# Hybrid attention and convolution layer on eight cores: first chunk's gated rows moved a stage later, and small work of the last stages placed anew

**Trace summary.** One profiled execution on the slowest core, in us unless ns is written; L12 is line 12 of the kernel. 1 busy time (PEld: TensorE's weight loads), 2 busy tenths in 40 slices (PEclk: granted clock), 3 DMA queues, 4 the chain that ended last, 5 costly groups with the idle time before them and its releaser, 6 DMA issues.

```text
span 1100.9 us, 17497 instructions; the slowest of 8 cores (1084.4 to 1100.9 us)
## 1 busy us (share of the span) xinstructions
PE 1024.8 (93%) x5260; PEld 495.0 (45%) x5362; DVE 624.7 (57%) x969; ACT 520.3 (47%) x693; POOL 159.9 (15%) x193
## 2 busy tenths in 40 slices
PE   4988989999999999989888989999999999999995
PEld 2444545454444454754333434444444444444442
DVE  2785355444442345886944646565656565656587
ACT  5534356576766768657982432222222222222143
POOL 1111033011300202743421200000000000000023
PEclk9999999999999999999999999999999999999998
DMA  8968244243412216413388653121212121312034
GB/s 281 313 203 260 65 133 126 77 117 91 125 49 55 67 30 167 119 46 117 101 277 168 166 131 107 48 101 53 97 57 97 57 96 58 93 62 77 1 126 180
DMA packets 74985, 126.41 MB, mean 115 GB/s; under 512 B 24048, under 2 KB 41072, under 8 KB 74352
## 3 DMA queue, kind: packets, MB, share of 16 engines
q1 hardware_dynamic: 57712, 121.05, 35.7%
q10 hardware_dynamic: 17184, 4.25, 2.5%
HBM read 103.65 MB, written 17.37 MB: 110 GB/s over the span
## 4 chain that ended last, share of the span: by engine, by line
PE 76%; DMA 6%; issue 5%; DVE 5%; ACT 3%; SPq 2%; POOL 2%; ACTq 0%; DVEq 0%; POOLq 0%
PE ps_JB L743 19%; PE ps_SA L762 18%; PE ps_SA L584 10%; PE ps_JB L645 9%; PE ps_OB L607 7%; PE ps_JB L640 3%; PE ps_SA L726 3%; DMA sb_BIG<-sb_BIG 2%; ACT sb_BIG L851 2%; PE ps_JB L607 2%; DMA sb_BIG<-w_in 1%; DMA q_scratch<-sb_BIG 1%; DVE sb_BIG L1284 1%; PE ps_SA L640 1%; PE ps_TB L618 1%
## 5 line engine op out<-in xcount | busy, mean ns | idle before, releaser
L851 ACT ACTIVATE sb_BIG<-ps_SA 128x1024 bf16<-128x1024 f32 (+1 forms) x288 | 278.9, 998 | 89.3 <-PE ps_SA L584 66.3
L743 PE MATMUL ps_JB<-sb_BIG 128*128 128x512 bf16 x1002 | 227.2, 381 | 4.9 <-ACT sb_BIG L896 3.8
L762 PE MATMUL ps_SA<-sb_BIG 128*128 128x512 bf16 x1005 | 226.3, 379 | 4.6 <-DVE sb_BIG L1284 1.8
L896 ACT ACTIVATE sb_BIG<-ps_JB 128x512 f32<-128x512 f32 x128 | 76.0, 596 | 296.0 <-PE ps_JB L743 291.8
L1284 DVE TENSOR_TENSOR sb_BIG<-ps_SA,sb_BIG 128x1024 f32<-128x1024 f32 x128 | 156.6, 1224 | 53.6 <-PE ps_SA L762 53.4
L584 PE MATMUL ps_SA<-sb_BIG 80*128 80x512 bf16 (+3 forms) x640 | 175.3, 355 | 11.7 <-ACT sb_BIG L851 9.5
L743 PEld LDWEIGHTS ps_JB<-sb_BIG 128*128 128x128 bf16 x1024 | 100.4, 98 | 126.4 <-issue 7.1
L762 PEld LDWEIGHTS ps_SA<-sb_BIG 128*128 128x128 bf16 x1024 | 96.7, 98 | 128.9 <-issue 23.4
L1234 DVE TENSOR_TENSOR sb_BIG<-sb_BIG 128x512 bf16<-128x512 f32 x128 | 88.3, 691 | 115.8 <-ACT sb_BIG L896 115.7
L645 PE MATMUL ps_JB<-sb_BIG 128*128 128x512 bf16 x526 | 132.1, 382 | 7.1 <-DVE sb_BIG L1148 3.2
L607 PE MATMUL ps_OB<-sb_BIG 128*128 128x512 bf16 (+3 forms) x493 | 129.1, 349 | 6.5 <-DVE sb_BIG L1186 5.0
(11 more groups left out here) (132 smaller groups left out, 965.7 us busy)
## 6 DMA issues: line engine op xcount, KB each, us to landing
sb_BIG<-w_m SPq DMA_DIRECT2D x32, 1024.0 KB, 6.1
sb_BIG<-x_loc SPq DMA_DIRECT2D x48, 512.0 KB, 6.3
sb_BIG<-w_in SPq DMA_DIRECT2D x10, 1024.0 KB, 13.3
y<-sb_BIG SPq DMA_DIRECT2D x15, 512.0 KB, 2.6
sb_BIG<-r_scratch SPq DMA_DIRECT2D x16, 256.0 KB, 4.2
sb_BIG<-k_scratch SPq DMA_DIRECT2D x8, 512.0 KB, 5.6
sb_BIG<-wtap SPq DMA_DIRECT2D x8, 512.0 KB, 4.6
sb_BIG<-w_out SPq DMA_DIRECT2D x8, 512.0 KB, 5.6
```

Of the source, the lines that this page charges most:

```text
L743: ins = pe.matmul(JB[ft % 2][:], lhsT=W1B[fb % 2][:, k, ft * 128:(ft + 1) * 128], rhs=HN[:, k, 512 * tc:512 * (tc + 1)], start=(k == 0), s ...
L762: ins = pe.matmul(SA[ti % 2][:, half * 512:(half + 1) * 512], lhsT=FF[:, ii % 2, ft, 128 * ti:128 * (ti + 1)], rhs=W2B[:, fb % 2, ft, half ...
L851: a_exp.on(act.activation(out=PTb[:, wi % 3, 0:w], in_=SA[wi % 2][:, 0:w], func=AF.Exp, scale=0.125))
L896: a_rl.on(act.activation(out=rl[:, ft % 2, :], in_=JB[ft % 2][:], func=AF.Relu))
```

**Timings so far.**

- time, median of 3 runs: 1104.71 us (1100.92 to 1188.86)
- profiled execution, its time: 1102.57 us
- profiled execution, span of the slowest core: 1100.9 us
- span of the other cores: 1084.4 to 1098.7 us
- TensorE busy: 1024.8 us (93%)
- VectorE busy: 624.7 us (57%)
- ScalarE busy: 520.3 us (47%)
- GpSimd busy: 159.9 us (15%)
- mean granted TensorE clock, slowest core: 0.986
- HBM read, written: 103.65 MB, 17.37 MB

**Reference program.**

```python
xn = rms_norm(h, g_mix_norm[l])
proj = xn @ w_in[l]                                  # 1024 -> 2560
q, k, v, u = split(proj)                             # 512, 512, 512, 1024
attn = moba_attention(rope(q), rope(k), v)           # own block + 3 selected blocks of 256, 8 heads x 64
a, gte = split(u + b_glu)
conv = a * sigmoid(gte)                              # gated rows
conv = swish(layer_norm(causal_depthwise_conv31(conv) + b_dw))
h = h + concat([attn, conv]) @ w_out[l]
hn = rms_norm(h, g_mlp_norm[l])
h = h + square(relu(hn @ w_mlp_in[l])) @ w_mlp_out[l]   # 1024 -> 4096 -> 1024
return rms_norm(h, g_final)
```

**Change tried.** The eight "g" and "a" jobs of chunk 0 go from the opening into the slots of chunk 0's attention, with the conversion of the two weight groups that they use; all four key jobs of the next tile go into the opening. The division "fin" is placed head by head in four slots in place of one. The squares for the LayerNorm go from GpSimd to ScalarE, in two halves, and the sums get other slots. Four row loads of the residual and the order of ReLU, squaring and norms around the first MLP block are changed. A small activation runs at ScalarE's start.

```diff
             if c == 0:
-                parts = [kinds[k] for k in ("Vo", "Ko", "Vn", "Kn", "Q", "G")]
+                parts, late = [kinds[k] for k in ("Vo", "Ko", "Vn", "Kn", "Q")], kinds["G"]
+            elif c == 1:
+                parts = [kinds["Ko"], kinds["Vo"][:2], late, kinds["Vo"][2:], kinds["Kn"], kinds["Q"], kinds["Vn"], kinds["G"]]
...
-            jobs = [job for job in JOBS if job[0] in (po, pn)] + ...
-            G = [[] if job in ((2, "K", 0), (2, "K", 1)) else [("jp", job_no[job]), ("job", job_no[job])] for job in jobs] + [[]]
+            late = [job for job in JOBS if c == 1 and job[0] == 1 and job[1] in "ga"]
+            ahead = [(2, "K", i) for i in range(4)]
+            jobs = [job for job in JOBS if (job[0] in (po, pn) or job in late) and job not in ahead] + ...
+            G = [[("jp", job_no[job]), ("job", job_no[job])] for job in jobs] + [[]]
+            if c == 1:
+                for n, j in enumerate(range(j0, j0 + 4)):
+                    G[6 + n].append(("sq", j))
+                    G[8 + n].insert(0, ("sc", j))
+                    if x_next(j) is not None:
+                        G[9 + n].append(("ldx", x_next(j)))
+                    G[10 + n // 2].append(("tr", j))
+                for g in range(2):
+                    G[g] = [("cw", 3 + g, 0), ("cw", 3 + g, 1)] + G[g]
...
# end of the opening slot (before: "g" and "a" jobs between gate and the end, ldw 3 and 4 and cw 3 and 4 earlier)
+            job_half(0, 2, "K", 0), ("gate", 0), ("mx", 0, 0), ("bw", 0), ("qr", 0), ("mx", 0, 1), ("mx", 0, 2), ("mx", 0, 3), ("sel", 0), ("von", 0),
+            job_half(1, 2, "K", 0), job_half(0, 2, "K", 1), job_half(1, 2, "K", 1), ("bt", 0), ("br", 0), job_half(0, 2, "K", 2), job_half(1, 2, "K", 2),
+            job_half(0, 2, "K", 3), job_half(1, 2, "K", 3), ("ldw", 3, 0), ("ldw", 3, 1), ("ldx", 12), ("ldw", 4, 0), ("ldw", 4, 1),
+            ("ldx", 13), ("cs", 3), ("ldx", 14), ("ldx", 15), ("ldx", 16),
...
-            for kind, k in zip(("den", "rec", "rw", "bc", "fin") if m < 7 else ("den",), lag):
+            for kind, k in zip(("den", "rec", "rw", "bc") if m < 7 else ("den",), lag):
                 slots[e + k][1].insert(0, (kind, m))
+            for q in range(4 if m < 7 else 0):
+                slots[e + lag[4] + q][1].insert(0, ("fin", m, q))
...
-                at(s_[2] + 1, ("s1", u // 4), ("sqy", u // 4))
-                at(s_[2] + 6, ("s2", u // 4))
+                at(s_[2] + 1, ("sqy", u // 4, 0))
+                at(s_[2] + 2, ("sqy", u // 4, 1))
+                at(14 + (3 * u + 5) * 40 // 48 + 1 if u < 15 else s_[2] + 1, ("s1", u // 4))
+                at(14 + (3 * u + 11) * 40 // 48 + 1 if u < 15 else s_[2] + 4, ("s2", u // 4))
...
-        at(120, ("h1", 10), ("h1", 11), ("h1", 12), ("h1", 13))
+        at(120, ("h1", 10), ("h1", 11))
...
-                return "a" if item[1] < 8 and item[1] % 2 == 0 else "v"
+                return "a" if item[1] < 8 and item[1] % 2 == 0 or 9 <= item[1] < 12 else "v"
...
# ScalarE
+                elif kind == "sqy":
+                    a_sqy.on(act.activation(out=sq[:, cols], in_=yv[:, ct].rearrange("p b c -> p (b c)")[:, cols], func=AF.Square))
...
+            act.activation(out=warm[:], in_=ident[:, 0:1], func=AF.Square)
...
             for i in range(16):
+                if i == 13:
+                    up_act(0, [0])
                 if i + 2 < 16:
                     rms_act(i + 2, i + 2)
+                if i == 13:
+                    up_act(0, [1])
+                turn_hn(i)
                 if i == 14:
-                    up_act(0)
-                turn_hn(i)
+                    up_act(0, [2, 3])
...
# VectorE
+                if i == 14:
+                    up_dve(0, [0, 1])
                 if i + 1 < 16:
                     scale_hn(i + 1)
...
                 if i == 14:
-                    up_dve(0)
+                    up_dve(0, [2, 3])
...
# SyncE, after the last slot
             write_rc(7)
             spread_rc(7)
-            for i in range(14, 16):
+            for i in range(12, 16):
+                sp.wait_ge(v_h1.h, i - 8)
                 load_h1(i)
```

More of the change, by code:

```diff
@@ L95, in build_program @@
         mhalf1 = sb("mhalf1", [128, 1])
+        warm = sb("warm", [128, 1])
         st4 = sb("st4", [128, 3, 4])
@@ L279, in build_program @@
         d_cvc, v_bz, p_bd, v_bd, v_hc, t_cv = sem("d_cvc"), sem("v_bz"), sem("p_bd"), sem("v_bd"), sem("v_hc"), sem("t_cv")
-        p_sqy, v_s1, v_s2, t_mom = sem("p_sqy"), sem("v_s1"), sem("v_s2"), sem("t_mom")
+        a_sqy, v_s1, v_s2, t_mom = sem("a_sqy"), sem("v_s1"), sem("v_s2"), sem("t_mom")
         v_lnm, p_lnr, v_ln, a_th, v_cv = sem("v_lnm"), sem("p_lnr"), sem("v_ln"), sem("a_th"), sem("v_cv")
@@ L354, in stage_groups @@
             po, pn = 2 * c, 2 * c + 1
-            jobs = [job for job in JOBS if job[0] in (po, pn)] + ([job for job in JOBS if job[1] == "h"] if c == 3 else [])
-            G = [[] if job in ((2, "K", 0), (2, "K", 1)) else [("jp", job_no[job]), ("job", job_no[job])] for job in jobs] + [[]]
+            late = [job for job in JOBS if c == 1 and job[0] == 1 and job[1] in "ga"]
+            ahead = [(2, "K", i) for i in range(4)]
+            jobs = [job for job in JOBS if (job[0] in (po, pn) or job in late) and job not in ahead] + ([job for job in JOBS if job[1] == "h"] if c == 3 else [])
+            G = [[("jp", job_no[job]), ("job", job_no[job])] for job in jobs] + [[]]
             j0 = 8 * c + 4
+            if c == 1:
[7 more added lines that the diff above has]
+                    G[g] = [("cw", 3 + g, 0), ("cw", 3 + g, 1)] + G[g]
             for n, j in enumerate(range(j0, min(j0 + 8, NT))):
+                if c == 1 and n < 4:
+                    continue
                 g, lag = (n, 1) if n < 4 else (len(jobs) - 10 + 2 * (n - 4), 2)
@@ L403, in build_program @@
             job_half(0, 1, "V", 2), ("tr", 7), job_half(1, 1, "V", 2), ("sc", 9), job_half(0, 1, "V", 3), job_half(1, 1, "V", 3),
-            ("cw", 2, 0), ("ldw", 3, 0), job_half(0, 1, "K", 0), ("kw", 0), job_half(1, 1, "K", 0), ("ldw", 3, 1), job_half(0, 1, "K", 1),
-            ("ldw", 4, 0), job_half(1, 1, "K", 1), job_half(0, 1, "K", 2), ("ldw", 4, 1), job_half(1, 1, "K", 2), job_half(0, 1, "K", 3),
-            ("ldx", 10), ("cw", 2, 1), ("kw", 1), ("ldx", 11), job_half(1, 1, "K", 3), ("tr", 8), ("cw", 3, 0), job_half(0, 1, "Q", 0),
@@ L407, in build_program @@
[L407 to L415, removed]
+            ("cw", 2, 0), ("ldx", 10), job_half(0, 1, "K", 0), ("kw", 0), job_half(1, 1, "K", 0), ("ldx", 11), job_half(0, 1, "K", 1),
@@ new lines, in build_program @@
+            job_half(1, 1, "K", 1), ("tr", 8), job_half(0, 1, "K", 2), ("cw", 2, 1), ("sq", 10), job_half(1, 1, "K", 2), job_half(0, 1, "K", 3),
+            ("sc", 10), ("kw", 1), job_half(1, 1, "K", 3), ("tr", 9), ("cs", 2), ("sq", 11), job_half(0, 1, "Q", 0), job_half(1, 1, "Q", 0),
+            job_half(0, 1, "Q", 1), ("oh",), job_half(1, 1, "Q", 1), ("sc", 11), ("tr", 10), ("kw", 2), job_half(0, 1, "Q", 2),
+            job_half(1, 1, "Q", 2), ("km", 0), job_half(0, 1, "Q", 3), job_half(1, 1, "Q", 3), ("tr", 11), ("ka", 0), ("ka", 1),
@@ L416, in build_program @@
         ]))
-        slots.append((None, [job_half(n, 2, "K", i) for i in range(2) for n in range(2)]))
+        slots.append((None, []))
         A_SLOTS = len(slots)
@@ L510, in build_program @@
                 if kind == "jp":
-                    b = ("J0", "J1", "S0", "S1", "S2", "S3")[n_job % 6] if si < A_SLOTS - 1 else ("J0", "J1")[n_job % 2]
+                    b = ("J0", "J1", "S0", "S1", "S2", "S3")[n_job % 6] if si < A_SLOTS else ("J0", "J1")[n_job % 2]
                     n_job += 1
@@ L828, in piece @@
                         a_hg.on(act.activation(out=sg[:, 0:256], in_=b[:, 256:512], func=AF.Tanh, bias=bg_half[:, idx:idx + 1], scale=0.5))
+                elif kind == "sqy":
+                    ct, half = item[1:]
+                    cols = slice(1024 * half, 1024 * half + 1024)
+                    wait_read(act, ("cv", 4 * ct + 3))
+                    if ct >= 1:
+                        act.wait_ge(v_s2.h, ct)
+                    a_sqy.on(act.activation(out=sq[:, cols], in_=yv[:, ct].rearrange("p b c -> p (b c)")[:, cols], func=AF.Square))
                 elif kind == "th":
@@ L844, in _ @@
             d_vecs.on(act.dma_start(out=vecs[:], in_=vecs_d), 16)
+            act.wait_ge(d_ident.h, 16)
+            act.activation(out=warm[:], in_=ident[:, 0:1], func=AF.Square)
             for si, (wi, items) in enumerate(slots):
@@ L1056, in piece @@
                     ct = item[1]
-                    dve.wait_ge(p_sqy.h, ct + 1)
+                    dve.wait_ge(a_sqy.h, 2 * ct + 2)
                     v_s2.on(dve.tensor_reduce(out=lnst[:, 1, ct, :], in_=sq.rearrange("p (b c) -> p b c", c=32), op=ALU.add, axis=AX.X))
@@ L1191, in _ @@
                 for item in items:
```

(11 more changed lines are left out.)

**Effect.** Slower: a run takes 1.6% more time than it did.

The change made the kernel slower: 1119.02 us median (1117.56 to 1186.27) against 1102.82 us of the kernel before beside it (1098.31 to 1188.86), a ratio of 1.0156 with an interval of 1.0107 to 1.0206. The highest values are disturbed executions and are left out of the ratio. The span of the slowest core is 1117.6 us, and all eight cores lie between 1109.7 and 1117.6 us.

What follows compares the result with a forecast made beforehand. TensorE was taken to bound the kernel, busy 1024.8 of 1100.9 us, so only idle time and lost clock could be won. The terms 2 - 4.5 - 3 - 1 gave about -7 us: 1097 us, range 1086 to 1107 us.

Steps and rivals of the forecast that it cites:

- 14 us of work moves and is not saved: First chunk's eight gated jobs leave the opening for the first attention chunk, where TensorE is nearly full: 14 us moved.
- about even, some 2 us worse: The opening, before the first attention chunk, was expected to change little, some 2 us for the worse.
- the whole early part: The opening and first attention chunk together, entered in the forecast's sum as 2 us slower.
- 4 to 6 us of new waiting: Head of the attention stage: converting two weight groups loaded last, after the selection, makes 4 to 6 us of waiting.
- strongest other way: Late weights block ScalarE and VectorE at the attention stage's head for 13 to 20 us; time 1112 us.
- 3 to 4 us of the gap at 137.5 us: Four GpSimd divisions in a row no longer hold up the next rows' norm: 3 to 4 us of TensorE's gap go.
- 4.5 us for the convolution: Sums and squares no longer stand ahead of the convolution's evictions: 3 us and 1 to 2 us of clock back.
- 1 us for the projection: The 4.7 us wait for a residual addition mostly stays; fewer loads ahead of the last divisions may give 1 us.
- 3 us for the first ReLU: First ReLU and squares go ahead of the last rows' norms: the 3.2 us wait before the MLP goes.

**Why the prediction was wrong.**

The forecast was 1097 us, a gain of 7 us; measured was 1119.02 us, a ratio of 1.0156. The main cause is the move of the gated rows out of the opening. With those rows put back, and with them the order, the evictions and the weight loads of the first two stages, the kernel took 1088.61 us: the move costs 30.4 us, and the rest of the change gains 15.5 us.

**The step that failed is "14 us of work moves and is not saved", with an opening that is "about even, some 2 us worse".** The sum put the whole early part at 2 us: the moved work neutral, the first chunk longer by it and the opening shorter, and 4 to 6 us of new waiting. Measured, chunk 0 was done 29.4 us later, by the medians of the cores. The opening did not get shorter. It ends with a chain that TensorE hardly takes part in: scores of the block selection, maxima on VectorE, transposes, a write of the bias to HBM and a read back, 19.7 us on core 0 from the selection's scores to the first attention scores. The gated jobs had filled that time. Without them TensorE waited 3.5 and 6.2 us in it, and the first scores came at 83.2 us in place of 84.2 us, though 10.4 us of multiplications had left the opening (eight jobs out, two others in, 48 multiplications of 0.216 us). Two runs show it from the other side. With 48 useless multiplications put into the waits the first scores came at 84.2 us. With the weights loaded early and half of the gated jobs put back there they came at 83.5 us, chunk 0 got 11.5 us shorter than with the weights early alone (for these jobs, and for a weight conversion and norms that went to earlier places with them), and the kernel was at 1.0025 of before, against 1.0080. So all but some 3 us of the work was free where it stood, and it was paid for where it went: 10.4 us of the 29.4 us by which chunk 0 ended late. This could have been read beforehand: in the kernel before the read of the bias landed at 80.9 us and the first scores came at 84.2 us (medians), so that no more than 3.3 us was to be won by emptying the opening. The waits of before do not show it, because work hid the chain; one has to ask what the work that is taken away was hiding.

**The late weights** were priced at 4 to 6 us of new waiting. Loaded early, with all else as after, the kernel took 1112.17 us, 6.9 us less; in chunk 0 TensorE's idle time fell by 4.1 us, as priced, and the clock's loss by 3.4 us, which was not in the price. The mechanism was right and the size a little low. The strongest other way of the prediction, that these weights alone cost 13 to 20 us, had the right sign and the wrong cause: without their lateness the kernel is still slower than before, by 0.8%.

**The waiting and the clock in chunk 0**, beyond the weights' share, were not in the sum, and all the waiting and the clock together are the larger part of the loss. TensorE's idle time in chunk 0 rose from 8.5 to 19.7 us, and the granted clock, which had been full there, cost up to 9.5 us by its records (medians of the cores). Waits there that the kernel before had not, or had shorter: gated jobs behind VectorE's evictions (5.1 us), transposes in pairs on one bank (3.5 us), keys of a head (3.5 us). In the opening six banks of PSUM take turns for the products, in the attention slots two. What each of these costs by itself was not tried. The 10.4 us of moved work, 11.2 us more of idle time and 9.5 us of clock add up to 31.1 us, against the 30 us by which chunk 0's attention got longer (113.1 against 83.1 us); the figure for the clock also counts time in which TensorE was idle. Which of the waits, taken away alone, would give how much stays open, but for the late weights.

In core 0 the clock was 0.50, that is 1.2 GHz, from 80 to 90 us, after TensorE had waited 6.2 us. The page "TensorE: Matmul & The Clock Gate" of the Trainium skill (Terms) puts the loss at the time at the lower clock times one minus the ratio, an estimate of 5 us for these 10 us. The trace agrees for the time in which TensorE had work: twelve multiplications of 512 columns took 5.33 us there and 2.75 us at the full clock. But keeping the clock up did not win the loss back. With the useless multiplications the clock was 1.00 from 70 to 80 us and 0.77 from 80 to 90 us, TensorE then waited 6.2 us in place of 2.8 us for the late weights, and the clock's loss in chunk 0 stayed (9.4 us); the time was 1121.25 us. With the weights early as well that loss was 2.7 us smaller than with the weights early alone, and the time was no better (ratio 1.0148 against 1.0080).

**The divisions.** That splitting them would close 3 to 4 us of the gap at 137.5 us was wrong: with the gated rows put back and the divisions split, chunk 0's attention took 82.3 us against 83.1 us before, and TensorE's idle time in it was 7.8 us against 8.5 us. The chain that the profile of the kernel before follows back does run through those four divisions, 1.3 to 1.6 us each from 154.2 us on, but taking them apart gave under 1 us. What holds that gap open was not found.

**The late stages** came out as forecast in sum, which is partly luck. The prediction had 4.5 us for the convolution, 1 us for the projection and 3 us for the first ReLU, 8.5 us. By the medians of the cores, with the gated rows put back, the time from chunk 2's end to the projection fell from 157.6 to 152.1 us, the projection from 56.7 to 55.3 us, and the stretch from the first up to the first down multiplication from 16.1 to 14.4 us: 5.5, 1.4 and 1.7 us, 8.6 us in all. TensorE's wait of 4.8 us for the convolution's evictions, which every core had before, was at most 1.3 us then. The ReLU was priced too high because its wait of 3.2 us was read on the slowest core; on the eight cores it was 1.4 to 4.2 us, 2.0 us in the middle. The time itself, which the slowest core makes, fell by 15.5 us, since that core came closer to the others. In the kernel before it stood 3.6 to 10.2 us above the median of the cores in the seven runs beside this one, and in four runs with this part of the change 2.6 to 3.5 us. In the profiled run of before these were 8.6 us (1100.9 against 1092.3 us), made in the projection (62.6 against 56.7 us) and up to the first down multiplication (18.9 against 16.1 us). That was not foreseen.

**What to carry to other kernels.**

Work that stands under a chain of small steps (a selection, a round trip through HBM) can be free, and the waits show no gap that would tell so; before it is moved, follow the chain from its first to its last step and see which of the two ends later without the work. Moved work is added to the time when its old place is not shortened without it and its new place is full. And a gap seen next to a slow helper engine is not yet caused by it.

**What was not expected of the hardware.**

A higher granted clock did not give back the time that its records suggest. In the kernel with the weights early the clock's records give 6.1 us of loss in chunk 0; useless multiplications cut that to 3.4 us, and chunk 0 still ended at 191.6 us in both: it began 0.9 us later, and 1.2 us more went into waits. What happened in the eight cores also differs: with weights early and useless multiplications together, cores 0, 3 and 5 had their first scores at 84.3 to 84.8 us and cores 1, 2 and 4 at 89.4 to 89.9 us, with the same program; some 2 to 4 us of that lay already ahead of the selection's scores.
